# Expert output rows added into one sum per token by an accumulating scatter, in an encoder layer with 64 experts

### What is the reference?

```python
def swiglu(x, wg, wu, wd):
    return (jax.nn.silu(x @ wg) * (x @ wu)) @ wd

# eidx, ew: 8 of 64 experts for each token, with their weights
def step(acc, blk):
    tok, wts, e = blk
    y = swiglu(h[tok], we_gate[e], we_up[e], we_down[e]) * wts[:, None]
    return acc.at[tok].add(y), None
...
y = swiglu(h, ws_gate, ws_up, ws_down) + routed_experts(...)
x = x + gt2 * y
return rmsnorm(x, g_final)
```

### What does the change do?

The scatter adds its rows in DRAM into one row per token (`sum_dram`, 512 x 1024, 2 MB), which SyncE fills with zeros in the attention part. Each scatter waits for the landing of the one ahead of it. The ranks and their columns go (`rhs9` becomes `rhs6`). The final stage reads 2 MB, multiplies and adds both halves on VectorE, and squares a whole row at once on ScalarE; TensorE has no part in it.

```diff
@@ SyncE
+                if u == UNITS:
+                    sp.wait_ge(pool_c, 12)
+                    sp.dma_start(sum_dram.rearrange("(p a) (b f) -> p (a b) f", a=NT, b=4),
+                                 bview(zero_row[:], 0, [[0, 4 * NT], [1, 256]])).then_inc(s_zero, 16)
...
             for n in range(NT):
-                src = pair_dram[n * P * TOPK:(n + 1) * P * TOPK, :].rearrange("(p q) d -> p q d", q=TOPK)
-                buf, b = pairs[n % PBUF], n % PBUF
-                sp.dma_start(buf[:, :, 512:1024], src[:, :, 512:1024]).then_inc(s_pair[2][b], 16)
-                ...
-                for i in range(2):
-                    sp.dma_start(buf[:, 4 * i:4 * i + 4, 0:512],
-                                 src[:, 4 * i:4 * i + 4, 0:512]).then_inc(s_pair[i][b], 16)
+                sp.dma_start(sums[:, n, :], sum_dram[n * P:(n + 1) * P, :]).then_inc(s_sum[n], 16)
@@ GpSimd
-            def scatter(n, k):
+            def scatter_add(n, k, before_it, added):
                 pool.wait_ge(act_y, n + 1)
                 pool.wait_ge(dve_y, n + 1)
+                if added is None:
+                    pool.wait_ge(s_zero, 16)
+                else:
+                    pool.wait_ge(s_scatter[before_it], added)
                 pool.sem_inc(pool_seq, 1)
-                pool.indirect_dma_start(pair_dram, bass.IndirectOffsetOnAxis(ap=idx_r[:, k, :], axis=0), ysb[k], None,
-                                        bounds_check=last_pair, oob_is_err=False).then_inc(s_scatter[k], 16)
+                pool.indirect_dma_start(sum_dram, bass.IndirectOffsetOnAxis(ap=idx_r[:, k, :], axis=0), ysb[k], None,
+                                        bounds_check=last_token, oob_is_err=False,
+                                        compute_op=ALU.add).then_inc(s_scatter[k], 16)
@@ the period of GpSimd
                 low_quarter(e + 2, (k + 2) % RING, k % 2, QUARTERS - 1)
                 if not isinstance(e, int) or e:
-                    scatter(e - 1, (k - 1) % RING)
+                    scatter_add(e - 1, (k - 1) % RING, (k - 2) % RING,
+                                None if isinstance(e, int) and e == 1 else 16 * (2 * i + (k - 2) // RING + 1))
@@ VectorE, routing
-            for n in range(NT):
-                ins = dve.tensor_tensor_scan(kth[:, n, :], ones[:, 0:NE], sel[:, n, :], 0.0, ALU.mult, ALU.add)
-            link(ins)
-            link(dve.tensor_scalar(rhs9[:, :, :, 1, 2], kth, -1.0, None, ALU.add))
@@ VectorE, final stage (the sums of eight rows go)
+            def token_sum(n):
+                f = fin[:, n, :]
+                dve.wait_ge(s_sum[n], 16)
+                link(dve.tensor_tensor(f[:, 0:512], sums[:, n, 0:512], gt2[:, 0:512], ALU.mult))
+                link(dve.tensor_tensor(f[:, 0:512], f[:, 0:512], x2[:, n, 0:512], ALU.add))
+                dve.tensor_tensor(f[:, 512:1024], sums[:, n, 512:1024], x2[:, n, 512:1024], ALU.add).then_inc(dve_sum, 1)
+
+            def normalized(n):
+                f = fin[:, n, :]
+                dve.wait_ge(act_fss, n + 1)
                 variance(n, n + 1, dve_fv, n + 1)
                 dve.wait_ge(act_fsd, n + 1)
                 inverse_root(n, n + 1, None)
                 dve.wait_ge(s_gfin, 16)
+                dve.scalar_tensor_tensor(out=f, in0=f, scalar=rs[:, n:n + 1], in1=gfin[:], op0=ALU.mult,
+                                         op1=ALU.mult).then_inc(dve_fin, 1)
+
+            token_sum(0)
+            for n in range(NT):
+                if n < NT - 1:
+                    token_sum(n + 1)
+                normalized(n)
@@ TensorE, final stage
-            for n in range(NT):
-                ...
-                pe.matmul(bank[4 + n % 2][:, :], ident[:], x2[:, n, 512:1024], start=True, stop=False)
-                pe.wait_ge(s_pair[2][n % PBUF], 16 * (n // PBUF + 1))
-                for q in range(TOPK):
-                    mm = pe.matmul(bank[4 + n % 2][:, :], ident[:], pairs[n % PBUF][:, q, 512:1024], start=False,
-                                   stop=(q == TOPK - 1))
-                mm.then_inc(pe_sum, 1)
```

More of the change, by code:

```diff
@@ L115 @@
 BT_UNIT = 4
-PBUF = 3
 OVF = 2
@@ L126, in build @@
     xn_dram = nc.dram_tensor("xn_dram", [S, D], F32, kind="Internal").ap()
-    pair_dram = nc.dram_tensor("pair_dram", [S * TOPK, D], F32, kind="Internal").ap()
+    sum_dram = nc.dram_tensor("sum_dram", [S, D], F32, kind="Internal").ap()
     with ExitStack() as ctx:
@@ L213, in build @@
                   for i in range(2)]
-        pairs = [at(8192 * i, 8192).rearrange("p (q d) -> p q d", q=TOPK) for i in range(PBUF)]
+        sums = at(0, 4096).rearrange("p (n d) -> p n d", n=NT)
         fin = at(C_XG, 4096).rearrange("p (n d) -> p n d", n=NT)
@@ L234, in build @@
         bg_rows = sb("bg_rows", [16, P])
-        ss2 = sb("ss2", [P, NT])
+        zero_row = sb("zero_row", [P, 256])
         bg_half = sb("bg_half", [P, 16])
@@ L271, in build @@
         wsum = sb("wsum", [P, NT])
-        kth = at(C_OH + 256, 256).rearrange("p (n e) -> p n e", n=NT)
         posm = sb("posm", [P, NT, NE])
-        rhs9 = shared[:, :].bitcast(BF16).rearrange("p (n e c a) -> p n e c a", n=NT, e=NE, c=3)
+        rhs6 = shared[:, 0:768].bitcast(BF16).rearrange("p (n e c a) -> p n e c a", n=NT, e=NE, c=2)
         tri = sb("tri", [P, P], BF16)
@@ L278, in build @@
         slot_id = at(C_WR + 512, 640).rearrange("p (b s) -> p b s", b=5)
-        info = sb("info", [P, NE + OVF, 3])
+        info = sb("info", [P, NE + OVF, 2])
         idx_t = sb("idx_t", [P, 4, 1], U32)
@@ L318, in build @@
         s_scatter = [sem(f"s_scatter_{i}") for i in range(RING)]
-        s_pair = [[sem(f"s_pair_{i}_{j}") for j in range(PBUF)] for i in range(3)]
+        s_zero = sem("s_zero")
+        s_sum = [sem(f"s_sum_{n}") for n in range(NT)]
         s_out = sem("s_out")
@@ L416, in build @@
         dve_sum = sem("dve_sum")
-        pe_sum = sem("pe_sum")
         act_fss = sem("act_fss")
@@ L629, in _ @@
             for n in range(NT):
-                if n >= PBUF:
-                    sp.wait_ge(pe_sum, n - PBUF + 1)
-                src = pair_dram[n * P * TOPK:(n + 1) * P * TOPK, :].rearrange("(p q) d -> p q d", q=TOPK)
-                buf, b = pairs[n % PBUF], n % PBUF
-                sp.dma_start(buf[:, :, 512:1024], src[:, :, 512:1024]).then_inc(s_pair[2][b], 16)
-                if n >= PBUF:
-                    sp.wait_ge(dve_sum, 2 * (n - PBUF) + 1)
-                for i in range(2):
-                    sp.dma_start(buf[:, 4 * i:4 * i + 4, 0:512],
-                                 src[:, 4 * i:4 * i + 4, 0:512]).then_inc(s_pair[i][b], 16)
+                sp.dma_start(sums[:, n, :], sum_dram[n * P:(n + 1) * P, :]).then_inc(s_sum[n], 16)
             for n in range(NT):
-                sp.wait_ge(dve_fin, 2 * n + 2)
+                sp.wait_ge(dve_fin, n + 1)
                 sp.dma_start(out[0, n * P:(n + 1) * P, :], fin[:, n, :]).then_inc(s_out, 16)
@@ L669, in _ @@
             pool.memset(onesb[:], 1.0).then_inc(pool_c, 1)
+            pool.memset(zero_row[:], 0.0).then_inc(pool_c, 1)
             def lo_part(lo, full, hi, ready, n, done):
@@ L716, in _ @@
                       channel_multiplier=0, allow_small_or_imprecise_dtypes=True).then_inc(pool_c, 1)
-            pool.memset(rhs9[:, :, :, 0, 2], 0.0).then_inc(pool_c, 1)
+            pool.memset(rhs6[:, :, :, 0, 2], 0.0).then_inc(pool_c, 1)
             for n in range(NT):
-                pool.iota(rhs9[:, n, :, 0, 0], pattern=[[0, NE]], base=0, channel_multiplier=1,
+                pool.iota(rhs6[:, n, :, 0, 0], pattern=[[0, NE]], base=0, channel_multiplier=1,
                           allow_small_or_imprecise_dtypes=True).then_inc(pool_c, 1)
[L723 to L729, removed]
+                pool.memset(rhs6[:, n, :, 0, 1], 128.0 * n - 1024.0).then_inc(pool_c, 1)
+            last_token = pool.to_reg(S - 1)
             def gather(n, k):
@@ L776, in _ @@
                 period(e // TURN, e % TURN)
-            scatter(NE - 1, (NE - 1) % RING)
+            scatter_add(NE - 1, (NE - 1) % RING, (NE - 2) % RING, 16 * ((NE - 2) // RING + 1))
             passes = pool.value_load(ovlist[0:1, 65:66], min_val=0, max_val=16)
+            with pool.If(passes > 0):
+                pool.wait_ge(s_scatter[0], (NE // RING + 1) * 16)
             with pool.If(passes > 1):
@@ L781, in _ @@
                     for k in range(OVF):
-                        scatter(NE + 2 * i + k, k + 1)
+                        scatter_add(NE + 2 * i + k, k + 1, OVF - k,
+                                    i * 16 + (NE // RING + k) * 16)
                         gather(NE + 2 * i + 2 + k, k + 1)
@@ L787, in _ @@
                 for k in range(OVF):
-                    scatter(NE + 2 * (passes - 1) + k, k + 1)
+                    scatter_add(NE + 2 * (passes - 1) + k, k + 1, OVF - k, passes * 16 + (NE // RING - 1 + k) * 16)
         @block.scalar
@@ L964, in y_out @@
                     act.wait_ge(s_scatter[k], scattered)
```

(31 more changed lines are left out.)

### Where does the old version spend its time?

How to read it: one execution, slowest core, us unless ns; L and a number is a source line. 1 busy time by engine, 2 the same in 40 slices (tenths; PEclk the granted TensorE clock), 3 DMA queues, 4 the chain that set the end, 5 groups by cost and what they waited for, 6 DMA issues and landing times.

```text
span 1346.8 us, 16725 instructions
## 1 busy us (share of the span) xinstructions
PE 1247.4 (93%) x5462; PEld 873.8 (65%) x5463; DVE 805.3 (60%) x1503; ACT 551.6 (41%) x856; POOL 486.5 (36%) x326
## 2 busy tenths in 40 slices
PE   1899999999999998888999999999999999999856
PEld 1777787877775445455676777677677767767522
DVE  8536501432453345769877777777777777777327
ACT  3332223433331013034556555555665555566211
POOL 1334443224551003113454454445445444444200
PEclk9799999999999999899999999999999999999878
DMA  9767533023117231347899998999999999999278
GB/s 356 237 219 235 179 94 94 17 62 113 50 30 289 104 146 48 126 164 292 301 374 355 348 359 330 344 353 341 345 365 352 378 371 380 361 374 356 103 259 306
DMA packets 118096, 333.72 MB, mean 248 GB/s; under 512 B 18691, under 2 KB 67362, under 8 KB 89250
## 3 DMA queue, kind: packets, MB, share of 16 engines
q1 hardware_dynamic: 97936, 299.48, 60.4%
q0 software_dynamic: 19008, 33.60, 6.6%
q10 hardware_dynamic: 1106, 0.05, 0.0%
HBM read 328.82 MB, written 39.90 MB: 274 GB/s over the span
## 4 chain that ended last, share of the span: by engine, by line
PE 63%; DVE 7%; DMA 2%; POOL 1%; ACT 1%; issue 1%; SPq 0%; DVEq 0%; POOLq 0%; ACTq 0%
PE bank L2013 26%; PE bank L2033 17%; PE bank L1999 4%; PE bank L1911 4%; PE bank L1716 2%; PE bank L1874 2%; DMA arena<-pair_dram 2%; PE bank L1922 1%; PE bank L1938 1%; PE bank L2021 1%; PE bank L1828 1%; PE bank L1877 1%; DVE arena L1554 1%; POOL w_lo L673 1%; DVE gu_lo L1499 1%
## 5 line engine op out<-in xcount | busy, mean ns | idle before, releaser
L929 ACT CAST gu_hi<-arena 128x1024 fp32r<-128x1024 f32 x264 | 263.1, 1051 | 0.0
L2033 PE MATMUL bank<-arena 128*128 128x512 f32 x528 | 243.3, 604 | 12.7 <-DVE arena L1511 12.7
L1499 DVE TENSOR_TENSOR gu_lo<-arena,gu_hi 128x1024 fp32r<-128x1024 f32 x195 | 232.8, 1222 | 0.3
L736 POOL DMA_INDIRECT arena<-xn_dram,idx_t x66 | 82.5, 1251 | 387.5 <-DVE idx_t L1486 350.8
L673 POOL TENSOR_TENSOR gu_lo<-arena,gu_hi 128x1024 fp32r<-128x1024 f32 x69 | 171.8, 2493 | 132.9 <-ACT gu_hi L929 131.2
L2013 PE MATMUL bank<-gu_hi,rows_h 128*128 128x512 f32 x528 | 212.0, 401 | 1.4 <-DVE arena L1454 1.4
L2013 PE MATMUL bank<-gu_hi,rows_l 128*128 128x512 f32 x528 | 206.6, 391 | 0.0
L2013 PE MATMUL bank<-gu_lo,rows_h 128*128 128x512 f32 x528 | 205.8, 390 | 0.0
L673 POOL TENSOR_TENSOR w_lo<-arena,w_hi 128x1024 fp32r<-128x1024 f32 x46 | 119.7, 2605 | 224.1 <-ACT w_hi L820 224.1
L2033 PEld LDWEIGHTS bank<-arena 128*128 128x128 f32 x528 | 97.0, 194 | 111.8 <-issue 98.2
L1716 PE MATMUL bank<-h_hi,w_hi 128*128 128x512 f32 x368 | 148.6, 404 | 2.9 <-POOL w_lo L673 2.7
(11 more groups left out here) (278 smaller groups left out, 1672.4 us busy)
## 6 DMA issues: line engine op xcount, KB each, us to landing
arena<-in_we_gate SPq DMA_DIRECT2D x66, 1024.0 KB, 7.1
arena<-in_we_up SPq DMA_DIRECT2D x66, 1024.0 KB, 10.2
arena<-in_we_down SPq DMA_DIRECT2D x66, 1024.0 KB, 9.3
arena<-in_w_ada SPq DMA_DIRECT2D x24, 1024.0 KB, 7.4
arena<-in_w_in SPq DMA_DIRECT2D x46, 512.0 KB, 4.2
arena<-pair_dram SPq DMA_DIRECT2D x4, 2048.0 KB, 17.2
arena<-pair_dram SPq DMA_DIRECT2D x8, 1024.0 KB, 15.3
arena<-in_w_o SPq DMA_DIRECT2D x1, 4096.0 KB, 15.8
```

Of the source, the lines that this page charges most:

```text
L736: pool.indirect_dma_start(xg[k], None, xn_dram, bass.IndirectOffsetOnAxis(ap=idx_t[:, k, :], axis=0), bounds_check=last_token, oob_is_err= ...
L929: act.copy(quarters(gu_hi[b])[:, :, q], quarters(gu_full[s])[:, :, q]).then_inc(act_ehi, 1)
L1499: return dve.tensor_tensor(quarters(gu_lo[s])[:, :, q], quarters(gu_full[s])[:, :, q], quarters(gu_hi[b])[:, :, q].bitcast(F32), ALU.subtract)
L2033: mm = pe.matmul(bank[4 + i][:, :], aT[b][:, j, :], wd[s][:, j, 512 * i:512 * i + 512], start=(j == 0), stop=(j == 1))
```

### How long did it take before?

| | |
|---|---|
| Median of 3 runs | 1349.82 us |
| Profiled execution: own time, span | 1348.55 us, 1346.8 us |
| TensorE, VectorE, ScalarE, GpSimd busy | 93%, 60%, 41%, 36% of the span |
| Granted TensorE clock, mean | 0.975 of full |
| HBM read, written | 328.82 MB, 39.90 MB |
| GpSimd, one period from 1102.02 us: gather 1.28 us, low part 2.47 us, scatter 1.01 us, then idle until the next gather | 5.13 us idle |
| Last scatter: output block ready, scatter started | 1284.70 us, 1285.47 us |
| VectorE in the final stage: an operation over 512 columns | 0.69 us |
| Last VectorE operation starts; span ends | 1343.00 us, 1346.8 us |

### What happened to the run time?

The edit cost 0.74% of the run time.

The changed kernel takes 1360.77 us (median of 6 runs, 1356.89 to 1368.34) against 1350.24 us of the kernel before (6 runs, 1347.67 to 1358.2): a ratio of 1.0074, 95% interval 1.0042 to 1.0107. It is slower by 0.7%, where 1330 us was forecast. The profiled execution took 1360.51 us, its span is 1358.7 us, 11.9 us more than before.

A forecast was written before the change was run, and what follows sets the result against it. It took TensorE to set the expert loop's pace, busy throughout, with the DMA engines 92% busy. From 1349.8 us it took 28 for the final stage and 1 for the ranks, and added 9 for the loop: 1330 us, range 1312 to 1405.

The forecast's parts named there:

- the final stage: From the last scatter's start to the kernel's end: 61.3 us were to shrink to about 33, a gain of 28.
- dropping the ranks: Removing the ranks from the kernel was said to give perhaps 1 us.
- 0.15 us on each of 62 periods: In the expert loop, the loss put on waits between scatters and the add's destination reads together: 9 us.
- the chain of scatters: Expert loop: each scatter awaits the previous landing, 9.6 + 0.8 = 10.4 us against 10.2; expected nearly to fit by sliding later.
- the add's reads: Expert loop: the add also reads its destination, some 0.25 MB per expert on DMA engines already 92% busy.
- The strongest way to the other side: Expert loop: landings lengthen to 11 us, period 11.8; 62 periods cost 99 us against 29 gained, 1420 us.

### Why was the prediction wrong?

The prediction gave 1330 us: 28 us gained in the final stage, 1 us by dropping the ranks, and 9 us lost in the loop, 0.15 us on each of 62 periods, for the chain of scatters and the add's reads together. It measured 1360.77 us against 1350.24.

**The main cause.** An adding scatter takes more time of the DMA engines than a plain one, and they had none to spare. A 4 KB row that is added holds its engine for 327 ns (median), a plain one for 159; with the rows that take longer the mean is 216 ns more, which over 4096 rows, 16 engines and 66 blocks is 0.84 us of all engines per block. The loop's period was 10.2 us, with the engines busy for 93% of it, 80% by the loads of weights. That is 9.5 us, and with 0.84 more it exceeds the period. With the add the period became 10.97 us at a share of 0.94, and first to last scatter 705.0 us instead of 667.0. Two runs show it from both sides: with the add taken out and the waits left in, the kernel took 1318 us and a period 10.22 us; with the add left in and 0.5 MB less of weights per expert (1.2 us of the engines), it took 1317 us at 10.26 us. Two more show that it is not the waits between scatters that make the add dear: with two sums, so that a scatter waited for the one two ahead, the kernel took 1389 us at 11.20 us, and with two sums and 0.5 MB less of weights 1334 us at 10.28 us.

**The step that failed** is the term of the sum for the loop, "0.15 us on each of 62 periods". It measured 0.75 us a period from 700 to 1260 us, and 38 us in the loop in place of 9. The prediction saw that the add also reads its destination, 0.25 MB on engines 92% busy, and then priced it together with the chain at a sixth of a microsecond. The rows of before had the means for a better price: 0.92 x 10.2 = 9.4 us of the engines' time were taken, a 256 KB read at the 349 GB/s of that stretch is 0.75 us, and the sum, 10.15 us, leaves nothing idle in a period of 10.2. No kernel here kept the engines over 94% busy from 700 to 1260 us; at that share 10.15 us make a period of 10.8.

**The chain was given the wrong part.** The change makes each scatter wait for the landing of the one ahead. The prediction reckoned 9.6 us to land plus 0.8 us to the next issue against 10.2 us, and expected the scatter to slide later in the period until that fitted. The sliding was right: with nothing but this wait added to the kernel before, it took 1351.7 us, a ratio of 1.0009 (0.9992 to 1.0026), and a landing shrank to 9.3 us. In the changed kernel the chain is where the load becomes visible: 83% of the chain of waits from 700 to 1260 us is a scatter's landing. Its landings took 10.3 us (median), 39 of 51 scatters waited for the one ahead, and the gather issued behind the waiting scatter reached TensorE late (23 us of its waits). GpSimd's issue, which these landings include, grew from 1.0 to 1.9 us; how much of the longer landing is that, and how much the engines, was not separated. It is not what must be cured: with two sums ScalarE waited 223 us for weights instead, and the kernel took 1389 us. Why that is slower than with the tight chain is only partly known: the period was 11.20 us, and the second sum cost about 6 us in the final stage and some more ahead of the loop, but what made the period longer by another 0.2 us was not isolated.

**The strongest way to the other side** was named as a landing of 11 us in every phase, a period of 11.8 us and 1420 us. It was half right: the path did run through the landings, and 10.3 + 0.8 us is close to the period of 10.97. But the landing grew by 0.7 us and not by 1.4, and the loop lost 38 us and not 99; and without the tight chain the loop was no faster, so the longer landing is not the whole cause but one form in which the engines' load shows.

**The final stage** was forecast nearly right. The prediction had 61.3 us shrink to 33; it measured 30.5. The last adding scatter took 4.6 us for 4, the first 512 KB landed after 3.2 us for 4, the four tiles ran on VectorE at 4.7 us each for 5, and the table load ahead of the square root took 1.3 us for 2.

**Dropping the ranks** brought nothing that these profiles show: the loop's first scatter came 4.7 us later, not 1 us sooner, and of this 2.5 us arose in the first 48 us, long ahead of the zero fill. The same point lay between 618.2 and 625.0 us in the profiles of four kernels with equal work ahead of it, so 1 us cannot be told there.

The Trainium skill, "DMA: Bandwidth & Descriptors", section "Rules for kernel authors", says that an accumulating DMA reads its destination and writes it later. The trace agrees in time: the 327 ns of an adding 4 KB row are nearly the 309 ns of a plain 8 KB packet of weights. Its bytes do not show the read: the profile counts 314.14 MB read from HBM with the add and without it.

### What carries over to other kernels?

Before moving work into a DMA, work out the engines' own budget: their busy share times the period, plus what the new transfers hold them for, counting an adding row at twice the time of a plain one (327 and 159 ns for 4 KB here). A wait that looks too long for the period can be free if the instruction has room to slide, while engines that are 93% busy had no room for 8% of a period more. What saves a long final stage once is paid for in each of 66 blocks if the loop's scarce resource carries it, so price the loop first.

### What did the runs show of the hardware that was not expected?

GpSimd takes 1.6 to 1.9 us to issue an adding scatter of 128 rows (median 1.59 where the loop ran freely, 1.91 in the changed kernel), a plain one 1.01 us. The HBM bytes of the profile and the packets' sizes hide what an add costs, and the packets' times show it: 327 ns for 159.

VectorE's compare that makes the one-hot rows grew from 0.7 to 2.4 us in the changed kernel, without a change to it. It is not the add: with fewer weight bytes and the add in place its mean is 0.69 us, and with two plain scatters per block 1.53 us. What decides is whether it meets GpSimd's subtraction of the low parts: 47 of 51 compares from 700 to 1260 us overlap one in the changed kernel, 49 of 50 with two sums (mean 1.61 us, and no scatter waits there), and 4 of 52 with fewer weight bytes. In the changed kernel:

```profile
949.28 2.38 POOL L665 TENSOR_TENSOR gu_lo<-arena,gu_hi 128x1024 fp32r<-128x1024 f32 x1
949.63 2.58 DVE L1460 TENSOR_TENSOR arena<-arena,posm 128x512 bf16<-128x512 f32 x1
```

With fewer weight bytes they stay apart:

```profile
908.05 2.44 POOL L666 TENSOR_TENSOR gu_lo<-arena,gu_hi 128x1024 fp32r<-128x1024 f32 x1
...
911.74 0.68 DVE L1461 TENSOR_TENSOR arena<-arena,posm 128x512 bf16<-128x512 f32 x1
```

In the first pair VectorE starts 0.35 us after GpSimd and ends 0.55 us after it, about the 0.68 us that it needs alone. The Trainium skill, "SBUF — State Buffer", section "Who interferes with whom", has it that a VectorE instruction with two SBUF inputs contends with a GpSimd instruction that reads SBUF; this pair agrees. It cost nothing here that could be told: VectorE still waited 77 us for TensorE in the stretch, and in the chain of waits the compare has 0.44 us of the 560.
